# Prompt attention with values as the stationary operand and split probabilities as the moving one

## The chip, the cores and the metric

The kernel runs on one core of a Trainium2 chip. The metric is the time of one execution in microseconds (us), as the device measures it. Engines are named as the profile names them: PE is TensorE's products, PEld its weight loads, DVE is VectorE, ACT is ScalarE, POOL is GpSimd, SP issues transfers.

## The reference

One inference step of a decoder layer with two groups of heads, attention (8 query heads, 2 key and value heads, head size 64) and retention, for a prompt of 1024 rows and 8 sample rows. The change touches only the prompt's attention. For each block of 128 queries three branches are computed and mixed by gates:

```python
def attend_shared(q, k, v, dist, valid, rel_bias):
    ...
    logits = jnp.einsum('bqhgd,bkhd->bqhkg', qg, k).astype(jnp.float32) * ATTN_SCALE + bias.astype(jnp.float32)[None]
    p = masked_softmax(logits, valid[None, :, None, :, None])
    o = jnp.einsum('bqhkg,bkhd->bqhgd', p.astype(v.dtype), v)
    return o.reshape(b, nq, NSA_HEADS, HEAD_DIM), p
...
def nsa_combine(gates, o_c, o_s, o_w):
    return gates[..., 0:1] * o_c + gates[..., 1:2] * o_s + gates[..., 2:3] * o_w
```

The branches are compressed keys (32 of them), selected blocks (16 blocks of 64 at most, which for 1024 rows is all of them, so a full causal attention) and a sliding window of 512.

## The kernel before

The program is a row of stages with a barrier on all engines between them: normalising, projection, compression, the sample's attention, the prompt's attention (`attend_prompt`), output projection. Only `attend_prompt` is changed. No scheduler orders it: each engine has its own written list of work, and the engines meet through semaphores.

Queries are taken in 8 tiles `t` of 128 rows. A tile is a row of 17 units: one compressed unit `c` for all heads, then for each of 8 heads a full unit `f` of `t + 1` key blocks (128 keys each) and a window unit `w` of `min(t, 4) + 1` blocks. A unit goes through these steps:

- `score` (PE, L1822 and L1823): query block times keys, the keys in a high and a low part, to PSUM banks 0 to 3, two banks for each of two units in turn.
- `bias` (DVE, L1740): logits plus bias strip into `unit_logits`, and the row minimum of the negated logits.
- `exp` (ACT, L1695): exponential in place, with the row sum read out behind it.
- `turn` (PE, L1834): a transpose for each key block, up to four to a chunk, into bank 4 or 5 in turn.
- `keep`: the chunk is copied from PSUM into `unit_pt`, even chunks on ACT (L1704), odd ones on DVE (L1681).
- `weigh` (PE, L1855): for each key block the turned probabilities are loaded as weights and 64 columns of values move; a product in full precision, which the profile shows as two instructions. Results lie with the queries in the partitions, banks 6 and 7.

The order is a software pipeline by unit: in step `i` PE scores unit `i`, turns unit `i - 3` and weighs unit `i - 5` (`LB, LE, LC, LT, LP = 1, 2, 3, 3, 5`), and DVE and ACT follow with lags of their own. At the end of a tile DVE divides by the sums and applies the gates (`tile_end`, L1769 to L1776), and GpSimd adds the branches (L1669), multiplies by the gate path (L1672), and the rows are written to memory. The next stage reads them.

Of the kernel before, what the change touches and what calls it, by code (L numbers as in the profile page):

```python
# [18 lines left out]
F32R = mybir.dt.float32r  # L19
# [1554 lines left out]
def attend_prompt(nc, s, io):  # L1574

    RL, RP = 5, 3
    m = Memory(nc, s.x_region)  # L1580
    full = m.put("bias_full", [P, H, T])
    wide = m.put("bias_window", [P, H, WIN + P])
    short = m.put("bias_short", [P, H, 2 * NBP])
    lg = m.put("unit_logits", [P, RL, T])
    pt = m.put("unit_pt", [P, RP, T])
    yt = m.put("y_tile", [P, 2, 512])
    zt = m.put("z_tile", [P, 2, 512])
    parts = m.put("branch_tiles", [P, 2, 2, 512])
# [3 lines left out]
    hot = Memory(nc, s.x_region + 4 * H * T + 4 * H * (WIN + P) + 4 * H * 2 * NBP).put("one_hot2", [33, NBP * P])  # L1592
    units = []
    for t in range(TT):
        units.append((t, "c", 0, 2))
        for h in range(H):
            units += [(t, "f", h, t + 1), (t, "w", h, min(t, WIN // P) + 1)]
    n_u = len(units)
    per_tile = 1 + 2 * H
    chunks = []  # L1600
    first_chunk = []
    for u, (_, _, _, n) in enumerate(units):
        first_chunk.append(len(chunks))
        chunks += [(u, b0, min(4, n - b0)) for b0 in range(0, n, 4)]
    first_chunk.append(len(chunks))
    by_act = [k % 2 == 0 for k in range(len(chunks))]
    n_by = lambda k, act: sum(1 for j in range(k) if by_act[j] == act)
    fulls = lambda u: u // per_tile
    HALF = T // 2

    LB, LE, LC, LT, LP = 1, 2, 3, 3, 5
    in_turn = lambda u: 0 <= u < n_u

    with ExitStack() as ctx:
        sem = s.semaphore
        small_in, near_in, short_out, short_kept = sem("a_small_in"), sem("near_in"), sem("short_out"), sem("short_kept")
        far_in, wide_ready = sem("far_in"), sem("wide_ready")
        z_in = [sem(f"z_in{b}") for b in range(2)]
        scored, biased, exped, c_ready = sem("scored"), sem("biased"), sem("exped"), sem("c_ready")
        turned, kept_v, kept_a = sem("a_turned"), sem("kept_v"), sem("kept_a")  # L1620
        weighed, c_used, tile_used = sem("weighed"), sem("c_used"), sem("tile_used")
# [29 lines left out]
        def _(pool):  # L1651
# [5 lines left out]
            pool.wait_ge(near_in, 16 * H)  # L1657
            pool.wait_ge(far_in, 16 * H)
            nc.gpsimd.tensor_copy(wide[:], full[:, :, T - WIN - P:T]).then_inc(wide_ready, 1)
            pool.wait_ge(wide_ready, 1)  # L1660
            nc.gpsimd.affine_select(out=wide[:, :, 0:P], in_=wide[:, :, 0:P], compare_op=ALU.is_gt, fill=MASK, base=0,
                                    pattern=[[0, H], [1, P]], channel_multiplier=-1).then_inc(wide_ready, 1)
            pool.wait_ge(wide_ready, 2)
            for t in range(TT):
                y = yt[:, t % 2, :]
                pool.wait_ge(c_used, t + 1)
                pool.wait_ge(tile_used, t + 1)
                for j in range(2):
                    nc.gpsimd.tensor_tensor(y, y, parts[:, t % 2, j, :], ALU.add).then_inc(y_added, 1)  # L1669
                    pool.wait_ge(y_added, 2 * t + j + 1)  # L1670
# [4 lines left out]
        def keep(k, engine_wait, copy, done):  # L1675

            u, b0, n = chunks[k]
            engine_wait(turned, k + 1)
            if u >= RP:
                engine_wait(weighed, u - RP + 1)  # L1680
            copy(pt[:, u % RP, P * b0:P * b0 + P * n], s.ps[:, 4 + k % 2, 0:P * n]).then_inc(done, 1)  # L1681

        @block.scalar
        def _(act):
            def exp(u):
                t, br, h, n = units[u]
                if br == "c":
                    act.wait_ge(c_ready, fulls(u) + 1)
                    nc.scalar.activation(lg[:, u % RL, 0:H * NBP], lg[:, u % RL, 0:H * NBP], ACT.Exp, scale=-1.0).then_inc(exped, 1)
                else:  # L1690
                    at = S_FW + 2 * H * (t % 2) + (0 if br == "f" else H) + h
                    act.wait_ge(biased, u + 1)
                    if t >= 2 and h == 0:
                        act.wait_ge(tile_used, t - 1)
# [3 lines left out]
            for i in range(n_u + LP):  # L1698
                if in_turn(i - LE):
                    exp(i - LE)  # L1700
                if in_turn(i - LT):
                    for k in range(first_chunk[i - LT], first_chunk[i - LT + 1]):
                        if by_act[k]:
                            keep(k, act.wait_ge, lambda out, in_: nc.scalar.activation(out, in_, ACT.Copy), kept_a)  # L1704

        @block.vector
        def _(dve):
# [5 lines left out]
            gate = lambda t, j: view(s.gates[:, t, j:j + 1], [3, H])  # L1713

            def bias(u):
                t, br, h, n = units[u]
                dve.wait_ge(scored, u + 1)
                if u >= RL:
                    dve.wait_ge(turned, first_chunk[u - RL + 1])
# [13 lines left out]
                else:  # L1733
                    if P * t == HALF and h == 0:
# [4 lines left out]
                    strip = full[:, h, T - P * n:T] if br == "f" or P * n <= WIN else wide[:, h, :]  # L1739
# [3 lines left out]
            def c_sums(u):  # L1743

                dve.wait_ge(exped, u + 1)
# [6 lines left out]
                step(tt(st[:, 72:80], st[:, 72:80], gate(units[u][0], 0), ALU.mult))  # L1752
                sync()

            def c_out(u):
                t = units[u][0]
                dve.wait_ge(weighed, u + 1)
                if t >= 2:
                    dve.wait_ge(y_out[t % 2], 16 * (t // 2))
                tt(heads(yt[:, t % 2, :]), heads(s.ps[:, 7, :]), per_head(72), ALU.mult).then_inc(c_used, 1)  # L1760

            def tile_end(t):

                u_last = per_tile * (t + 1) - 1
                c, r = S_FW + 2 * H * (t % 2), S_SCALE + 2 * H * (t % 2)
# [373 lines left out]
```

## Time and profile before

| | us |
|---|---|
| median of 3 runs (lowest, highest) | 1324.47 (1321.66, 1330.68) |
| span of the profiled execution | 1317.0 |
| the prompt's attention, first compressed bias to the end of the last scaling | 903.11 to 1181.98 |
| PE busy, of the span | 1094.8 (83%) |
| DVE, ACT, POOL busy, of the span | 490.0, 303.3, 207.8 |

No time of its own is given for the profiled execution beside its span; the median of the runs lies 7.5 us above that span. A busy engine is one that executes something; matmuls overlap in the engine's pipe, so pitches are read from starts in the timeline, not from the mean duration of one.

### The profile page before, as it was taken

The numbers are of one execution on the slowest core, as the hardware profiler recorded it, in microseconds if no ns is written. First come the engines' busy times: TensorE is split into PE (matmuls) and PEld (weight loads), VectorE is DVE, ScalarE is ACT, GpSimd is POOL, SyncE is SP. The second block draws the span as 40 slices with busy tenths as digits, with TensorE's granted clock in tenths as the row PEclk, the third lists the DMA queues.
The fourth block names the chain that finished last, engine by engine and source line by source line (L and its number), as shares of the span: only waits on it lengthen the run. The fifth ranks groups of instructions, "written<-read, shape, count | busy, mean of one in ns | idle before, by whom it ended". The sixth has DMA issues, their size and how long they took to land. (4 is left out here: it accounts for less than half of the span.)

```text
span 1317.0 us, 17629 instructions
## 1 busy us (share of the span) xinstructions
PE 1094.8 (83%) x6114; PEld 913.0 (69%) x6114; DVE 490.0 (37%) x1076; ACT 303.3 (23%) x713; POOL 207.8 (16%) x224
## 2 busy tenths in 40 slices
PE   6799887789899999923957556959999999985999
PEld 3578676677677887713946313958899999984876
DVE  5432323315221535521042235003666656633221
ACT  5210211112022323210000001003554454442110
POOL 3122112222000111241022530001211101100000
PEclk9999887889899999965678767556999999996999
DMA  5607100003322120047024852022100000006422
GB/s 176 163 1 208 65 1 1 0 0 108 144 76 97 43 87 17 0 72 143 14 70 123 171 169 61 1 79 83 33 18 17 17 1 17 9 1 239 138 78 68
DMA packets 99764, 92.63 MB, mean 70 GB/s; under 512 B 35856, under 2 KB 74320, under 8 KB 99536
## 3 DMA queue, kind: packets, MB, share of 16 engines
q1 hardware_dynamic: 80096, 75.30, 19.2%
q0 software_dynamic: 3504, 7.71, 2.5%
q10 hardware_dynamic: 16076, 8.50, 2.4%
q8 instruction: 49, 0.80, 0.3%
q14 instruction: 39, 0.32, 0.1%
HBM read 76.89 MB, written 23.49 MB: 76 GB/s over the span
## 5 line engine op out<-in xcount | busy, mean ns | idle before, releaser
L808 PE MATMUL ps<-w_high,x_high 128*128 128x512 f32 (+3 forms) x576 | 228.4, 397 | 12.6 <-PEq L128 7.3
L809 PE MATMUL ps<-w_low,x_high 128*128 128x512 f32 (+3 forms) x576 | 224.1, 389 | 0.0
L810 PE MATMUL ps<-w_high,x_low 128*128 128x512 f32 (+3 forms) x576 | 224.0, 389 | 0.0
L808 PEld LDWEIGHTS ps<-w_high,x_high 128*128 128x128 f32 (+1 forms) x576 | 105.7, 184 | 41.8 <-issue 10.0
L1855 PE MATMUL ps<-v_nat,unit_pt 128*128 128x64 f32 x1056 | 132.4, 269 | 0.0
L1855 PEld LDWEIGHTS ps<-v_nat,unit_pt 128*128 128x128 f32 x1056 | 128.8, 193 | 0.0
L810 PEld LDWEIGHTS ps<-w_high,x_low 128*128 128x128 f32 (+1 forms) x576 | 104.8, 182 | 29.1
L809 PEld LDWEIGHTS ps<-w_low,x_high 128*128 128x128 f32 (+1 forms) x576 | 105.2, 183 | 27.5
L1695 ACT ACTIVATE unit_logits<-unit_logits,a_stats 128x640 f32<-128x640 f32 (+7 forms) x128 | 92.9, 727 | 12.3 <-DVE a_stats L1740 11.9
L1681 DVE COPY unit_pt<-ps 128x512 f32<-128x512 f32 (+3 forms) x100 | 53.1, 531 | 92.1 <-PE ps L1834 91.7
L1834 PE MATMUL ps<-ident,unit_logits 128*128 128x128 f32 x544 | 84.7, 278 | 0.0
L473 POOL TENSOR_TENSOR stats<-stats,small 128x8 f32<-128x8 f32 (+3 forms) x35 | 40.4, 1153 | 237.4 <-DVE stats L687 221.2
L1822 PE MATMUL ps<-k_high,q_stack 128*128 128x512 f32 (+3 forms) x192 | 74.8, 389 | 2.4 <-DVE a_stats L1740 2.0
L1704 ACT ACTIVATE unit_pt<-ps 128x512 f32<-128x512 f32 (+3 forms) x100 | 45.2, 452 | 116.7 <-PE ps L1834 116.2
L1131 DVE TENSOR_TENSOR kcs<-ps,pe_t 128x512 f32<-128x512 f32 x32 | 29.6, 1024 | 102.6 <-PE ps L1154 102.6
L1834 PEld LDWEIGHTS ps<-ident,unit_logits 128*128 128x128 f32 x544 | 63.3, 142 | 4.1
L1154 PE MATMUL ps<-ident,raw_pages 128*128 128x128 f32 x128 | 24.7, 353 | 47.0 <-DMA raw_pages<-in_cache_cmp_k 40.8
L1740 DVE CUSTOM_DVE_ANT_0 unit_logits<-ps,bias_full 128x128 f32<-128x128 f32 (+7 forms) x96 | 62.5, 662 | 1.3 <-DVE branch_tiles L1776 0.8
L1823 PE MATMUL ps<-k_low,q_stack 128*128 128x512 f32 (+3 forms) x192 | 61.8, 345 | 0.0
L1669 POOL TENSOR_TENSOR y_tile<-y_tile,branch_tiles 128x512 f32<-128x512 f32 x16 | 20.4, 1275 | 251.9 <-DVEq L1778 251.3
L2003 PE MATMUL ps<-w_high,x_high 128*128 128x512 f32 (+1 forms) x144 | 58.3, 405 | 0.3 <-DVE w_low L1951 0.3
L2005 PE MATMUL ps<-w_high,x_low 128*128 128x512 f32 (+1 forms) x144 | 57.5, 399 | 0.0
(281 smaller groups left out, 1635.0 us busy)
## 6 DMA issues: line engine op xcount, KB each, us to landing
w_raw<-in_w_in SPq DMA_DIRECT2D x56, 256.0 KB, 4.9
tmp_skew<-tmp_table SPq DMA_DIRECT2D x8, 576.0 KB
x_tile<-in_x_prompt SPq DMA_DIRECT2D x8, 512.0 KB
bias_full<-tmp_skew SPq DMA_DIRECT2D x16, 256.0 KB, 3.3
y_rows_in<-tmp_y SPq DMA_DIRECT2D x8, 512.0 KB
x_rows<-in_x_prompt SPq DMA_DIRECT2D x16, 256.0 KB
out_y_prompt<-out_rows SPq DMA_DIRECT2D x16, 256.0 KB
w_raw<-in_w_out SPq DMA_DIRECT2D x12, 256.0 KB, 5.7
```

The source lines that it names most:

```text
L808: nc.tensor.matmul(out, s.xh[:, k, rows], s.wh[:, k, 0:w], start=(k == 0), stop=False)
L809: nc.tensor.matmul(out, s.xh[:, k, rows], s.wl[:, k, 0:w], start=False, stop=False)
L810: ins = nc.tensor.matmul(out, s.xl[:, k, rows], s.wh[:, k, 0:w], start=False, stop=(k == KT - 1))
L1681: copy(pt[:, u % RP, P * b0:P * b0 + P * n], s.ps[:, 4 + k % 2, 0:P * n]).then_inc(done, 1)
L1695: nc.scalar.activation(lg[:, u % RL, 0:P * n], lg[:, u % RL, 0:P * n], ACT.Exp, scale=-1.0, bias=st[:, S_MIN + u % RL:S_MIN + u % RL + 1], ...
L1740: nc.vector.tensor_tensor_reduce(out=lg[:, u % RL, 0:P * n], in0=pair[:, 0:P * n], in1=strip, scale=-1.0, scalar=-FLOOR, op0=ALU.add, op1= ...
L1822: nc.tensor.matmul(out, q(h), s.kh[:, j, h // G, k0 + c:k0 + c + w], start=True, stop=False)
L1823: last = nc.tensor.matmul(out, q(h), s.kl[:, j, h // G, k0 + c:k0 + c + w], start=False, stop=True)
L1834: last = nc.tensor.transpose(s.ps[:, 4 + k % 2, P * b:P * b + P], lg[:, u % RL, P * (b0 + b):P * (b0 + b) + P], s.ident[:])
L1855: last = nc.tensor.matmul(s.ps[:, 6 + j, HD * h:HD * h + HD], pt[:, u % RP, P * b:P * b + P], s.v[:, j, t + 1 - n + b, HD * (h // G):HD * ...
L2003: nc.tensor.matmul(to, yh[:, k, rows], s.wh[:, k, :], start=(k == 0), stop=False)
L2005: ins = nc.tensor.matmul(to, yl[:, k, rows], s.wh[:, k, :], start=False, stop=(k == KT - 1))
```

## The change

- Two heads that share their keys and values form a pair, and a pair's branch is one item; a tile is the compressed item and 8 items, in the order full 01, full 23, window 01, window 23, then the same for heads 4 to 7. An item has one unit for each head through `score`, `bias` and `exp`.
- The values are split once at the start into a high part and the rest (`v_high_low`, 64 columns each, side by side). They become the stationary operand.
- `turn` puts two key blocks of both heads into one bank, 512 columns (256 for a last odd block). ACT copies the chunk as the high part (`keep_high`), then DVE subtracts it from the bank for the low part (`keep_low`), one chunk after the other, always on these two engines.
- `weigh` runs two chunks behind `turn`: for each key block two products of 256 columns in the reduced number form, high and low probabilities, on the same values. The result has the value columns in the partitions: high values' share in the upper 64, low values' in the lower 64.
- Two pairs of a branch are one group. Its result is copied by ACT (`keep_turned`), turned back by four transposes (a chunk of kind `o` in the same two banks), and DVE scales it by sums and gates (`keep_o`). GpSimd adds four slices a tile in place of two.
- The separate window bias table is dropped; its masked block becomes 128 more columns of `bias_full`.
- The pipeline is by item: in item `j` the engines score, bias and exponentiate the heads of item `j + 1` between the chunks of item `j`.

```diff
+    RL, RP = 6, 4
...
+    items = []
     for t in range(TT):
+        items.append((t, "c", None, 2))
+        for kv in range(HKV):
+            for br in "fw":
+                for pair in (2 * kv, 2 * kv + 1):
+                    items.append((t, br, pair, (t if br == "f" else min(t, WIN // P)) + 1))
+    n_items = len(items)
+    per_tile = 1 + 2 * H // 2
+    units, units_of = [], []
+    for j, (t, br, pair, n) in enumerate(items):
+        units_of.append([len(units) + e for e in range(1 if br == "c" else 2)])
+        units += [(j, None)] if br == "c" else [(j, 2 * pair), (j, 2 * pair + 1)]
...
+    chunks, chunks_of = [], []
+    for j in range(n_items + 3):
+        first = len(chunks)
+        if j < n_items:
+            t, br, _, n = items[j]
+            chunks += [("c", j, 0, 2)] if br == "c" else [("m", j, b0, min(2, n - b0)) for b0 in range(0, n, 2)]
+        if closes(j - 2):
+            chunks.append(("o", j - 2, 0, 4))
+        chunks_of.append(list(range(first, len(chunks))))
...
+            def keep_high(k):
+                kind, j, b0, nb = chunks[k]
+                act.wait_ge(turned, k + 1)
...
+                    slot = low_no[k] - 1
+                    if slot >= RP:
+                        old = low_no.index(slot - RP + 1)
+                        act.wait_ge(weighed, high_no[old])
+                    nc.scalar.activation(ph[:, slot % RP, 0:2 * P * nb], s.ps[:, 4 + k % 2, 0:2 * P * nb], ACT.Copy).then_inc(kept_high, 1)
+
+            def keep_turned(j):
+                og, g = group_of(j), o_before(j)
+                act.wait_ge(weighed, high_no[last_chunk[units_of[j][1]]])
+                if g >= 2:
+                    act.wait_ge(turned, next(k for k, c in enumerate(chunks) if c[0] == "o" and o_no[k] == g - 1) + 1)
+                nc.scalar.activation(ot[:, g % 2, :], s.ps[:, 6 + og % 2, :], ACT.Copy).then_inc(ot_kept, 1)
+
+            exp(0)
+            for j in range(n_items + 3):
+                nxt = units_of[j + 1] if j + 1 < n_items else []
+                for e, k in enumerate(chunks_of[j]):
+                    if chunks[k][0] != "o":
+                        keep_high(k)
+                    if e < len(nxt):
+                        exp(nxt[e])
+                for u in nxt[len(chunks_of[j]):]:
+                    exp(u)
+                if closes(j - 1):
+                    keep_turned(j - 1)
...
+            def keep_low(k):
+                kind, j, b0, nb = chunks[k]
+                slot = (low_no[k] - 1) % RP
+                dve.wait_ge(kept_high, high_no[k])
+                tt(pl[:, slot, 0:2 * P * nb], s.ps[:, 4 + k % 2, 0:2 * P * nb], f32(ph[:, slot, 0:2 * P * nb]), ALU.subtract).then_inc(kept_low, 1)
+
+            def keep_o(k):
+                _, j, _, _ = chunks[k]
+                t, br, pair, _ = items[j]
+                at, b = sums_at(j, G * (pair // 2)), "fw".index(br)
+                scale = S_SCALE + 2 * H * (t % 2) + H * b + G * (pair // 2)
+                dve.wait_ge(exped, units_of[j][1] + 1)
+                if t >= 2:
+                    dve.wait_ge(y_ready, t - 1)
+                step(nc.vector.reciprocal(st[:, scale:scale + G], st[:, S_FW + at:S_FW + at + G]))
+                sync()
+                step(tt(st[:, scale:scale + G], st[:, scale:scale + G], gate(t, 3 * G * (pair // 2) + 1 + b, G), ALU.mult))
+                sync()
+                dve.wait_ge(turned, k + 1)
+                tt(parts[:, t % 2, b, G * (pair // 2):G * (pair // 2) + G, :], view(s.ps[:, 4 + k % 2, 0:1], [P, G], [1, P]),
+                   view(st[:, scale:scale + 1], [1, G], [0, P]), ALU.mult).then_inc(kept_o, 1)
...
+            bias(0)
+            for j in range(n_items + 3):
+                nxt = units_of[j + 1] if j + 1 < n_items else []
+                for e, k in enumerate(chunks_of[j]):
+                    if e < len(nxt):
+                        bias(nxt[e])
+                    if chunks[k][0] == "m":
+                        keep_low(k)
+                    if chunks[k][0] == "o":
+                        keep_o(k)
+                for u in nxt[len(chunks_of[j]):]:
+                    bias(u)
...
+            def turn(k):
+                kind, j, b0, nb = chunks[k]
+                if k >= 2:
+                    before = chunks[k - 2][0]
+                    if before == "m":
+                        pe.wait_ge(kept_low, low_no[k - 2])
+                    elif before == "c":
+                        pe.wait_ge(kept_high, high_no[k - 2])
+                    else:
+                        pe.wait_ge(kept_o, o_no[k - 2])
+                bank = s.ps[:, 4 + k % 2, :]
+                if kind == "o":
+                    pe.wait_ge(ot_kept, o_no[k])
+                    for b in range(4):
+                        last = nc.tensor.transpose(bank[:, P * b:P * b + P], ot[:, (o_no[k] - 1) % 2, P * b:P * b + P], s.ident[:])
+                else:
+                    pe.wait_ge(exped, units_of[j][-1] + 1)
+                    for b in range(nb):
+                        for e, u in enumerate(units_of[j]):
+                            at = P * (len(units_of[j]) * b + e)
+                            last = nc.tensor.transpose(bank[:, at:at + P], lg[:, u % RL, P * (b0 + b):P * (b0 + b) + P], s.ident[:])
+                last.then_inc(turned, 1)
...
-                j = 0 if br == "f" else 1
-                for b in range(n):
-                    last = nc.tensor.matmul(s.ps[:, 6 + j, HD * h:HD * h + HD], pt[:, u % RP, P * b:P * b + P],
-                                            s.v[:, j, t + 1 - n + b, HD * (h // G):HD * (h // G) + HD], start=(b == 0), stop=(b == n - 1))
+                pe.wait_ge(kept_low, low_no[k])
+                slot = (low_no[k] - 1) % RP
+                out = s.ps[:, 6 + og % 2, 256 * (pair % 2):256 * (pair % 2) + 256]
+                for b in range(nb):
+                    v = vhl[:, "fw".index(br), key_block(j, b0 + b), pair // 2, :]
+                    cols = slice(2 * P * b, 2 * P * b + 2 * P)
+                    nc.tensor.matmul(out, v, ph[:, slot, cols], start=(b0 + b == 0), stop=False)
+                    last = nc.tensor.matmul(out, v, pl[:, slot, cols], start=False, stop=(b0 + b == n - 1))
...
-            for i in range(n_u + LP):
-                if in_turn(i):
-                    score(i)
-                if in_turn(i - LT):
-                    turn(i - LT)
-                if in_turn(i - LP):
-                    weigh(i - LP)
+            n_weighed = 0
+            score(0)
+            for j in range(n_items + 3):
+                nxt = units_of[j + 1] if j + 1 < n_items else []
+                for e, k in enumerate(chunks_of[j]):
+                    if e < len(nxt):
+                        score(nxt[e])
+                    while j >= n_items and n_weighed < k:
+                        weigh(n_weighed)
+                        n_weighed += 1
+                    turn(k)
+                    if n_weighed == k - 2:
+                        weigh(k - 2)
+                        n_weighed += 1
+                for u in nxt[len(chunks_of[j]):]:
+                    score(u)
```

VectorE in tile 1 (two key blocks), before: `unit_pt` holds turned probabilities, `a_stats` minima and sums; the full head's and window head's bias steps (L1740 and its read-out) with a copy behind two of them.

```order
L1740 ISA unit_logits,a_stats<-ps,bias_full 128x256
L1740 ISA a_stats 128x1
L1740 ISA unit_logits,a_stats<-ps,bias_full 128x256
L1740 ISA a_stats 128x1
L1681 COPY unit_pt<-ps 128x256
```

The same place now, an item whose chunk list has a chunk `m` and a chunk `o` (the bias steps are L1791, `pt_low` is the low part of the probabilities).

```order
L1791 ISA unit_logits,a_stats<-ps,bias_full 128x256
L1791 ISA a_stats 128x1
L1798 TENSOR_TENSOR pt_low<-ps,pt_high 128x512
L1791 ISA unit_logits,a_stats<-ps,bias_full 128x256
L1791 ISA a_stats 128x1
L1808 RECIPROCAL a_stats<-a_stats 128x4
L1810 TENSOR_TENSOR a_stats<-a_stats,gates 128x4
L1813 TENSOR_TENSOR branch_tiles<-ps,a_stats 128x512
```

The subtraction, which waits for ScalarE's copy of the same chunk, now stands between the bias steps of the next item's two heads, and the scaling of a turned result behind the second.

TensorE in tile 1, before: one unit's score, the turn of the unit three before, the product of the unit five before (`v_nat` are the values).

```order
L1822 MATMUL ps<-k_high,q_stack 128x256
L1823 MATMUL ps<-k_low,q_stack 128x256
L1834 MATMUL ps<-ident,unit_logits 128x128 x2
L1855 MATMUL ps<-v_nat,unit_pt 128x64 x2
L1822 MATMUL ps<-k_high,q_stack 128x256
```

The same place now: first head's score, the turn, the product of the chunk two before, second head's score, the turn of a finished group's result.

```order
L1885 MATMUL ps<-k_high,q_stack 128x256
L1886 MATMUL ps<-k_low,q_stack 128x256
L1915 MATMUL ps<-ident,unit_logits 128x128 x4
L1943 MATMUL ps<-pt_high,v_high_low 128x256
L1944 MATMUL ps<-pt_low,v_high_low 128x256
L1943 MATMUL ps<-pt_high,v_high_low 128x256
L1944 MATMUL ps<-pt_low,v_high_low 128x256
L1885 MATMUL ps<-k_high,q_stack 128x256
L1886 MATMUL ps<-k_low,q_stack 128x256
L1909 MATMUL ps<-ident,o_turned_p 128x128 x4
```

One turn now serves both heads and waits for both exponentials; the product behind it belongs to the item just before, and no later unit's score stands between this turn and the next item's turn but those of the next item itself.

## Rows read from the trace of the kernel before

**Rows 1.** Windows by tile: length; busy PE, PEld, DVE, ACT, POOL; granted clock; DMA.
```profile
core 0 of [0], span 1317.0 us
...
903.11:918.04 14.93, 13.97 (x91) 12.69 (x91) 8.55 (x49) 8.30 (x38) 0.00 (x0) 0.76 0.00 0
918.04:938.41 20.37, 18.65 (x144) 17.90 (x144) 13.67 (x54) 12.05 (x44) 3.84 (x3) 0.92 0.09 28
938.41:963.18 24.77, 23.24 (x182) 21.98 (x181) 16.81 (x55) 13.53 (x39) 3.83 (x3) 1.00 0.08 22
963.18:995.27 32.09, 31.44 (x245) 28.95 (x245) 20.51 (x54) 17.60 (x44) 3.83 (x3) 1.00 0.06 17
995.27:1181.98 186.71, 184.16 (x1474) 174.82 (x1473) 110.51 (x252) 90.16 (x199) 15.34 (x12) 1.00 0.04 11
```

**Rows 2.** Groups by line: L1855; then source view of L1834 (ns min/median/max).
```profile
L1855 PE MATMUL ps<-v_nat,unit_pt 128*128 128x64 f32 x1056 | 132.4, 269 | 0.0
...
L1834 PE MATMUL ps<-ident,unit_logits x544: 270/273/435, 905.5 to 1176.3; 128*128 128x128 f32 x182
```

**Rows 3.** Timeline, tiles 1, 3 and 7: start us, duration us, engine, line.
```profile
928.78 0.28 PE L1823 MATMUL ps<-k_low,q_stack 128*128 128x256 f32 x1
...
928.90 0.38 PE L1834 MATMUL ps<-ident,unit_logits 128*128 128x128 f32 x2
...
929.31 0.42 DVE L1681 COPY unit_pt<-ps 128x256 f32<-128x256 f32 x1 [0.69 <-PE ps L1834]
...
980.18 0.60 PE L1834 MATMUL ps<-ident,unit_logits 128*128 128x128 f32 x4
...
1140.35 1.90 PE L1855 MATMUL ps<-v_nat,unit_pt 128*128 128x64 f32 x16
```

**Rows 4.** Groups by shape of VectorE in the stage: busy us, mean ns.
```profile
L1681 DVE COPY unit_pt<-ps 128x512 f32<-128x512 f32 x48 | 33.2, 691 | 48.4 <-PE ps L1834 48.3
...
L1740 DVE CUSTOM_DVE_ANT_0 unit_logits<-ps,bias_full 128x512 f32<-128x512 f32 x16 | 10.9, 686 | 0.6 <-DVE branch_tiles L1776 0.3
...
L1740 DVE CUSTOM_DVE_ANT_0 unit_logits<-ps,bias_full 128x1024 f32<-128x1024 f32 x8 | 9.7, 1215 | 0.0
...
L1740 DVE CUSTOM_DVE_ANT_0 unit_logits<-ps,bias_full 128x640 f32<-128x640 f32 x8 | 6.5, 816 | 0.0
L1740 DVE CUSTOM_DVE_ANT_0 unit_logits<-ps,bias_full 128x256 f32<-128x256 f32 x16 | 6.2, 419 | 0.3 <-DVE branch_tiles L1776 0.3
...
L1740 DVE CUSTOM_DVE_ANT_0 unit_logits<-ps,bias_full 128x128 f32<-128x128 f32 x16 | 4.2, 284 | 0.2
...
L1769 DVE RECIPROCAL a_stats<-a_stats 128x16 f32<-128x16 f32 x8 | 2.0, 244 | 0.0
```

**Rows 5.** Groups by shape of ScalarE, then its timeline in tile 1.
```profile
L1695 ACT ACTIVATE unit_logits<-unit_logits,a_stats 128x640 f32<-128x640 f32 x40 | 32.9, 822 | 3.8 <-DVE a_stats L1740 3.5
...
L1704 ACT ACTIVATE unit_pt<-ps 128x512 f32<-128x512 f32 x40 | 23.9, 597 | 52.7 <-PE ps L1834 52.7
L1695 ACT ACTIVATE unit_logits<-unit_logits,a_stats 128x512 f32<-128x512 f32 x16 | 11.4, 713 | 1.7 <-DVE a_stats L1740 1.7
...
L1695 ACT ACTIVATE unit_logits<-unit_logits,a_stats 128x1024 f32<-128x1024 f32 x8 | 9.1, 1141 | 0.1
...
L1695 ACT ACTIVATE unit_logits<-unit_logits,a_stats 128x128 f32<-128x128 f32 x16 | 6.2, 392 | 2.0 <-DVE a_stats L1740 2.0
L1704 ACT ACTIVATE unit_pt<-ps 128x256 f32<-128x256 f32 x12 | 4.6, 384 | 9.4 <-PE ps L1834 9.4
...
930.50 0.50 ACT L1695 ACTIVATE unit_logits<-unit_logits,a_stats 128x256 f32<-128x256 f32 x1
...
930.90 0.19 ACT L1695 ACTIVATION_READ_ACCUMULATOR unit_logits<-unit_logits,a_stats 128x1 f32 x1
```

**Rows 6.** Timeline at the stage's end: VectorE, then GpSimd.
```profile
1180.69 1.29 DVE L1776 TENSOR_TENSOR branch_tiles<-ps,a_stats 128x512 f32<-128x512 f32 x2 [3.37 <-PE ps L1855]
1182.21 2.60 POOL L1669 TENSOR_TENSOR y_tile<-y_tile,branch_tiles 128x512 f32<-128x512 f32 x2 [40.42 <-DVEq L1778]
```

More of the change, by code:

```diff
@@ L1591, in attend_prompt @@
     assert m.at <= 229368, m.at
-    hot = Memory(nc, s.x_region + 4 * H * T + 4 * H * (WIN + P) + 4 * H * 2 * NBP).put("one_hot2", [33, NBP * P])
-    units = []
+    zt = Memory(nc, s.rq_region + 4 * H * T).put("z_tile", [P, 2, 512])
+    hot = Memory(nc, s.x_region + 4 * H * (T + P) + 4 * H * 2 * NBP).put("one_hot2", [33, NBP * P])
+    items = []
     for t in range(TT):
-        units.append((t, "c", 0, 2))
-        for h in range(H):
-            units += [(t, "f", h, t + 1), (t, "w", h, min(t, WIN // P) + 1)]
@@ new lines, in attend_prompt @@
+    chunks, chunks_of = [], []
[7 more added lines that the diff above has]
+        chunks_of.append(list(range(first, len(chunks))))
+    upto = lambda kinds, k: sum(1 for c in chunks[:k + 1] if c[0] in kinds)
+    high_no = [upto("mc", k) for k in range(len(chunks))]
@@ L1609, in attend_prompt @@
+    low_no = [upto("m", k) for k in range(len(chunks))]
+    o_no = [upto("o", k) for k in range(len(chunks))]
+    last_chunk = {}
+    for k, (kind, j, _, _) in enumerate(chunks):
+        if kind != "o":
+            for u in units_of[j]:
+                last_chunk[u] = k
+    o_before = lambda j: sum(1 for i in range(j) if closes(i))
     HALF = T // 2
-    LB, LE, LC, LT, LP = 1, 2, 3, 3, 5
-    in_turn = lambda u: 0 <= u < n_u
     with ExitStack() as ctx:
@@ L1673, in _, with sums_at @@
                 pool.wait_ge(y_ready, t + 1)
[L1675 to L1681, printed above, removed]
+        def sums_at(j, head):
+            t, br, _, _ = items[j]
+            return 2 * H * (t % 2) + (0 if br == "f" else H) + head
         @block.scalar
@@ L1733, in bias @@
                 else:
-                    if P * t == HALF and h == 0:
+                    if P * t == HALF and head == 0:
                         if br == "f":
@@ L1805, in score @@
             def score(u):
-                t, br, h, n = units[u]
+                j, head = units[u]
+                t, br, _, n = items[j]
                 if u >= 2:
@@ L1824, in score @@
                 last.then_inc(scored, 1)
-            def turn(u):
-                pe.wait_ge(exped, u + 1)
-                for k in range(first_chunk[u], first_chunk[u + 1]):
-                    if k >= 2:
-                        j = k - 2
-                        pe.wait_ge(kept_a if by_act[j] else kept_v, n_by(j, by_act[j]) + 1)
-                    _, b0, n = chunks[k]
-                    for b in range(n):
-                        last = nc.tensor.transpose(s.ps[:, 4 + k % 2, P * b:P * b + P], lg[:, u % RL, P * (b0 + b):P * (b0 + b) + P], s.ident[:])
-                    last.then_inc(turned, 1)
@@ new lines, in weigh @@
+            def weigh(k):
+                kind, j, b0, nb = chunks[k]
+                if kind == "o":
+                    return
+                t, br, pair, n = items[j]
+                og = group_of(j)
+                if og >= 2 and b0 == 0 and (br == "c" or pair % 2 == 0):
+                    old = og - 2
+                    if old % 5 == 0:
+                        pe.wait_ge(c_used, old // 5 + 1)
+                    else:
+                        pe.wait_ge(ot_kept, 4 * (old // 5) + old % 5)
+                if kind == "c":
+                    pe.wait_ge(kept_high, high_no[k])
```

162 lines of the change are left out of this document (68 added, 94 removed).

## Prediction

> **What bounds the kernel now.** I read the stretches by query tile first [rows 1], cut at the starts of the compressed unit's bias step, then the groups of TensorE, then VectorE and ScalarE by shape, then the timeline for pitches. In all five stretches of the attention stage TensorE is the busy engine: 184.2 of 186.7 us in tiles 4 to 7, 31.4 of 32.1 in tile 3, still 14.0 of 14.9 in tile 0. VectorE has 110.5 and ScalarE 90.2 of the 186.7. So TensorE is the bound of the stage and the other two follow it with slack. The largest single TensorE group is the one the change replaces: 1056 products of 64 columns, L1855 [rows 2]. Sixteen of them stand in 1.90 us, the last one's own 0.27 included [rows 2, 3], which is a pitch of 0.108 us: 116 us with the pipe's ends, some 114 without. The granted clock is 1.00 from tile 2 on, 0.76 in tile 0 and 0.92 in tile 1 [rows 1].
>
> **What the change takes from TensorE.** 264 pairs of key block and head pair (4 pairs x (36 full + 30 window blocks)) now take two products of 256 columns each, 528 in place of 1056. No row shows them, but the score product of 256 columns in the same number form does: L1823 starts at 928.78 and the transposes behind it at 928.90 [rows 3], so 0.12 us. 528 x 0.12 = 63 us. Below, 0.108 (the pitch of the products removed) would give 57; above, the 0.20 by which a first such product precedes the second would give 106. I take 63. Turning the results back adds 32 turns of four transposes; four take 0.60 us, the last one's own 0.27 included, so a pitch of 0.11 [rows 2, 3]: 128 x 0.11 = 14 us. The turning of the probabilities keeps its 528 transposes. TensorE's own work thus falls by 114 - 63 - 14 = 37 us.
>
> **What it gives to the others.** VectorE copied half of the chunks, up to four blocks wide; now it subtracts for each of 152 chunks (112 of 512 columns, 40 of 256), and ScalarE copies each. With 0.69 us for 512 from PSUM [rows 4] and 0.42 for 256 [rows 3] the subtractions are 77 + 17 = 94 us, against the copies VectorE makes now: 33 us for 48 of 512 columns [rows 4], some 20 for 52 narrower ones. The 32 scalings of turned results take a reciprocal (0.24, [rows 4]), a small product and a 512 wide product (1.29 for two, [rows 6]); with the two waits on VectorE's own steps 1.15 us each, 37 us in place of some 10. VectorE's sum goes from 170 us (the five windows, [rows 1]) to 170 - 53 - 10 + 94 + 37, about 240 us of a 279 us stage.
>
> **The new chain is what decides.** A chunk of both heads is turned, then copied (ScalarE), then subtracted (VectorE), and only then may its bank be turned into again and its product start. And VectorE's order puts the second head's bias of the next item behind the first subtraction of this one, ScalarE's exponential follows that, and the next item's first turn waits for both heads' exponentials. So each item has a closed loop: turn, copy, subtract, bias, exponential. Before, turns ran three units behind the scores and products five, and nothing closed like this. I sum the loop from rows: turn 0.38 (two blocks) or 0.60 (four) [rows 3]; copy 0.38 or 0.60 [rows 5]; subtract 0.42 or 0.69 [rows 3, 4]; bias 0.28, 0.42, 0.69 for 1, 2, 4 blocks [rows 4]; exponential 0.39, 0.50, 0.71 [rows 5] plus 0.10, as its accumulator read ends 0.09 behind it; five hand-overs of 0.04 each (928.90 + 0.38 to 929.31 is 0.03, [rows 3]) = 0.2.
> One block (tile 0): 0.38 + 0.38 + 0.42 + 0.28 + 0.49 + 0.2 = 2.16 us an item. Two (tile 1): 0.60 + 0.60 + 0.69 + 0.42 + 0.60 + 0.2 = 3.11. Four (tile 3): 0.60 + 0.60 + 0.69 + 0.69 + 0.81 + 0.2 = 3.58. Three lies between, 3.35.
> Where an item is one chunk (tiles 0 and 1) there is a second hold: ScalarE's copy of a finished group stands ahead of the next item's copy and waits for a product that TensorE issues behind the next item's turn. That is the product's issue (0.24 or 0.48), its end (0.2) and a 0.6 copy, less the transposes' tail: 0.8 or 1.0 us, four times a tile.
> The compressed unit I price at 5 us a tile: sixteen small products, four dependent VectorE steps, exponential, turn, copy, and then both heads' bias and exponential one after another before the next turn. TensorE's part alone, about 2.8 us (16 x 0.11, a turn, two products), bounds it below; 7 is above, with every step in series.
>
> Tile 0: 5 + 8 x 2.16 + 4 x 0.8 = 25.4, before 14.9: **+10.4**. Tile 1: 5 + 24.9 + 4.1 = 34.0, before 20.4: **+13.6**. Tile 2: 5 + 26.8 = 31.8, before 24.8: **+7.0**. Tile 3: 5 + 28.6 + 4 x 0.4 (the scaling pushes the next bias back) = 35.2, before 32.1: **+3.1**.
>
> **Tiles 4 to 7.** Here I followed one item through the orders of the three engines. Five blocks (three chunks), from the start of its first turn: copy to 1.26, subtract to 1.95, bias (0.82, [rows 4]) to 2.8; ScalarE, with the first head's exponential between, copies chunk 2 until 2.8, then the second exponential (0.82 + 0.10, [rows 5]) until 3.75, and only then chunk 3 until 4.1; VectorE subtracts that until 4.5 and the next bias ends at 5.3, where the next subtraction begins instead of 1.26: 4.05 us. An item with a scaling needs 1.15 more: 5.2, mean 4.6. Eight blocks (bias 1.22, exponential 1.14): by the same path 6.05 without and 7.65 with the scaling, whose turn waits for the third chunk's subtraction: mean 6.85. Six and seven: 5.4 and 6.2. The sum: 20 items of five blocks x 4.6 = 92, 4 x (5.4 + 6.2 + 6.85) = 74, compressed 4 x 5 = 20, the last groups' way out 4.5: 190, before 186.7: **+3.6**. TensorE's 37 us are not lost in an account; they become waits, because VectorE's and ScalarE's part of each item is as long as TensorE's was.
>
> **The rest.** GpSimd adds four slices a tile in place of two; two took 2.60 [rows 6]. For seven tiles that lies under the next tile, for the last it is +2.6. The split of the values (one copy, one subtraction of 2048 columns) lies under the wait for the one-hot table and 64 small products ahead of the first score; uncovered it would cost some 5. The sum is 10.4 + 13.6 + 7.0 + 3.1 + 3.6 + 2.6 = **40 us**. **Clock:** a transpose takes 0.27 at 2.4 and 0.435 at 1.2 GHz [rows 2]. In tiles 0 and 1 TensorE would work 40 to 45% of each loop; the stage starts at the lower level, and I take it to stay there through these two tiles: 8 x 0.27 and 8 x 0.47 (the turns alone, four at twice the pitch) = **+6**. Together +46: the profiled span goes from 1317 to 1363, and the median of the runs, which lies 7.5 above that span, from 1324.5 to 1370.
>
> **Rivals.** *Faster: TensorE stays the bound.* If the orders overlap so well that only TensorE's work counts, the stage falls by 37 and the tail adds 2.6: 1290. For it: TensorE's busy share of 98 to 99% from tile 3 on [rows 1]. Its weight loads stand at 174.8 of 186.7 us [rows 1], and half of L1855's go. The Trainium skill (Perfetto Trace Analysis, Identifying the Most-Contended Engine) says that this share of weight loads, rather than of products, tells how far TensorE is from its limit, and to work on the most contended engine first; by that rule the time comes out at 1290. Against: the closed loops of tiles 0 to 3 are single instructions in series and don't care how busy TensorE is. It decides only if the bias of the second head did not stand behind the subtraction, and in the order it does. Chance 0.04.
> *Late tiles at TensorE's floor.* TensorE's work for tiles 4 to 7 is 3.7 us for five blocks, 4.2, 4.9 and 5.7 for six to eight, 0.45 a scaling, 2.8 a compressed unit: 156 us with the way out, 34 below my 190. Then the early tiles' loss and the late gain nearly cancel: 1336, within 1% of before. Chance 0.13.
> *Clock down through tile 3.* TensorE's work doubles to 4.65 us an item in tile 2 and 6.0 in tile 3, above both loops (3.35, 3.78): another +28, 1398. For it: the clock is at 0.76 and 0.92 in the first two tiles already. Against: tile 2 has 1.00 although VectorE's tile end leaves TensorE idle [rows 1]. Chance 0.12.
>
> **How the numbers follow.** The forecast has the remaining 0.71; its own range, from the bounds on the compressed unit (8 x -2.2 to +2) and on the products, is 1350 to 1390. Reaching towards the rivals on both sides until 0.2 is left out: 1342 to 1400. A measurement of this kernel tells about 1% (13 us) from no change. Faster by more: the first rival, 0.04. Within: the second, 0.13. Slower: 0.83.
>
> **What would show it.** In the changed profile TensorE should be busy for well under 90% of tiles 0 to 3, waiting there for ScalarE's exponentials (L1716); one item of tile 1 should take some 3.1 us from turn to turn; a 256 column product should pitch at 0.12; VectorE should be the engine with the least idle time in tiles 4 to 7, near 240 us over the stage. I am wrong if the late tiles shrink by more than 10 us (my path through three in-order engines is then too pessimistic), or if ScalarE and VectorE need more than 0.1 us to hand over, which 64 items of five hand-overs would turn into another 15 to 20 us.

## The result, and the profile after

The changed kernel takes 1340.9 us (median of four runs, 1336.6 to 1341.9) against 1323.6 for the one before on the same chip: ratio 1.012, interval 1.0094 to 1.0147. It is slower, by 17 us and not by 46: 1 us below the range that I gave. The profiled span is 1339.1 us.

The same cut as [rows 1], by query tile from the start of the compressed unit's bias step (L1775; tile 0 to 3, then tiles 4 to 7), in the changed kernel:
```profile
core 0: us, PE busy (x) PEld busy (x) DVE busy (x) ACT busy (x) POOL busy (x), PEclk, DMA share, GB/s
901.64:928.19 26.55, 20.65 (x89) 18.92 (x90) 11.63 (x54) 11.93 (x44) 0.00 (x0) 0.50 0.00 0
928.19:956.87 28.68, 20.29 (x129) 18.25 (x129) 17.50 (x61) 16.02 (x46) 6.37 (x5) 0.86 0.06 19
956.87:985.90 29.03, 23.51 (x160) 20.56 (x159) 22.20 (x68) 19.71 (x54) 6.38 (x5) 0.95 0.07 20
985.90:1018.32 32.42, 27.36 (x194) 23.42 (x195) 27.16 (x69) 24.26 (x56) 6.42 (x5) 1.00 0.05 17
1018.32:1202.30 183.98, 162.02 (x1160) 142.98 (x1159) 147.77 (x324) 125.26 (x260) 25.77 (x20) 1.00 0.04 11
```
Against [rows 1] tiles 0 to 3 are longer by 11.6, 8.3, 4.3 and 0.3 us, tiles 4 to 7 shorter by 2.7. TensorE is busy for 71 to 84% of tiles 0 to 3 and 88% of the others, where it was at 92 to 99. VectorE's five windows sum to 226 us (I had put 240), and with 80% of tiles 4 to 7 it is not, as I had it, the engine with the least idle time there: TensorE still is. So no engine is full any more; the three wait for each other. Of the waits of the stage, those that make up the loop (901.64 to 1202.30; engine, line, what it waited for, us in total, times, longest):
```profile
ACT pt_high L1732 <- PE ps L1915: 55.4, 64, 2.8
DVE pt_low L1798 <- ACT pt_high L1732: 49.1, 68, 3.5
PE ps L1915 <- ACT unit_logits L1716: 28.1, 30, 2.0
PEld ps L1915 <- DVE pt_low L1798: 22.6, 34, 1.8
ACT unit_logits L1716 <- DVE a_stats L1791: 20.1, 47, 2.3
```
That is the loop of the prediction, link by link: turn (L1915), copy (L1732), subtraction (L1798), bias (L1791), exponential (L1716), turn. One turn of it in tile 1, from the timeline (start, duration, and in brackets the idle time before):
```profile
947.38 0.63 PE L1915 MATMUL ps<-ident,unit_logits 128*128 128x128 f32 x4 [0.46 <-ACT unit_logits L1716]
...
948.04 0.60 ACT L1732 ACTIVATE pt_high<-ps 128x512 fp32r<-128x512 f32 x1 [0.81 <-PE ps L1915]
...
948.67 0.69 DVE L1798 TENSOR_TENSOR pt_low<-ps,pt_high 128x512 fp32r<-128x512 f32 x1 [0.72 <-ACT pt_high L1732]
...
949.74 0.51 ACT L1716 ACTIVATE unit_logits<-unit_logits,a_stats 128x256 f32<-128x256 f32 x1 [0.61 <-DVE a_stats L1791]
...
950.48 0.30 PE L1915 MATMUL ps<-ident,unit_logits 128*128 128x128 f32 x1 [1.53 <-ACT unit_logits L1716]
```
From turn to turn 3.10 us; the prediction had 3.11. GpSimd's way out has four additions in place of the two of [rows 6]:
```profile
1202.47 5.28 POOL L1692 TENSOR_TENSOR y_tile<-y_tile,branch_tiles 128x512 f32<-128x512 f32 x4 [31.26 <-DVE branch_tiles L1813]
```

### The profile page after: what moved, and what is told of

It reads as the page before. It is cut to its first block and busy times, and to the rows that moved or that the text cites. A ratio compares the mean times of both kernels' runs of the same rounds, so it can differ in the third digit from the quotient of the medians.

```text
span 1339.1 us, 17035 instructions
## 1 busy us (share of the span) xinstructions
PE 1083.3 (81%) x5714; PEld 886.0 (66%) x5714; DVE 546.1 (41%) x1193; ACT 361.3 (27%) x806; POOL 224.7 (17%) x240
## 5 line engine op out<-in xcount | busy, mean ns | idle before, releaser
L1915 PE MATMUL ps<-ident,unit_logits 128*128 128x128 f32 x544 | 92.1, 287 | 36.2 <-ACT unit_logits L1716 28.1
L1798 DVE TENSOR_TENSOR pt_low<-ps,pt_high 128x512 fp32r<-128x512 f32 (+1 forms) x152 | 93.4, 620 | 52.4 <-ACT pt_high L1732 49.1
L1716 ACT ACTIVATE unit_logits<-unit_logits,a_stats 128x640 f32<-128x640 f32 (+7 forms) x128 | 93.9, 734 | 21.9 <-DVE a_stats L1791 20.1
L1915 PEld LDWEIGHTS ps<-ident,unit_logits 128*128 128x128 f32 x544 | 61.6, 144 | 52.5 <-issue 23.3
L1732 ACT ACTIVATE pt_high<-ps 128x512 fp32r<-128x512 f32 (+1 forms) x152 | 80.5, 534 | 56.4 <-PE ps L1915 55.4
L1791 DVE CUSTOM_DVE_ANT_0 unit_logits<-ps,bias_full 128x640 f32<-128x640 f32 (+7 forms) x128 | 89.4, 701 | 6.6 <-PE ps L1886 5.6
L1692 POOL TENSOR_TENSOR y_tile<-y_tile,branch_tiles 128x512 f32<-128x512 f32 x32 | 41.0, 1281 | 258.7 <-DVE branch_tiles L1813 256.9
L1943 PE MATMUL ps<-pt_high,v_high_low 128*128 128x256 f32 x264 | 84.0, 337 | 0.0
L1131 DVE TENSOR_TENSOR kcs<-ps,pe_t 128x512 f32<-128x512 f32 x32 | 29.7, 1025 | 104.1 <-PE ps L1154 104.1
L1944 PE MATMUL ps<-pt_low,v_high_low 128*128 128x256 f32 x264 | 70.8, 287 | 0.0
L1885 PE MATMUL ps<-k_high,q_stack 128*128 128x512 f32 (+3 forms) x192 | 67.4, 352 | 0.8 <-DVE a_stats L1791 0.7
L523 ACT ACTIVATE w_high<-w_raw 128x512 fp32r<-128x512 f32 (+1 forms) x56 | 33.1, 608 | 100.4 <-PE ps L810 98.3
```

The source lines that it names most:

```text
L1716: nc.scalar.activation(lg[:, u % RL, 0:P * n], lg[:, u % RL, 0:P * n], ACT.Exp, scale=-1.0, bias=st[:, S_MIN + u % RL:S_MIN + u % RL + 1], ...
L1732: nc.scalar.activation(ph[:, slot % RP, 0:2 * P * nb], s.ps[:, 4 + k % 2, 0:2 * P * nb], ACT.Copy).then_inc(kept_high, 1)
L1791: nc.vector.tensor_tensor_reduce(out=lg[:, u % RL, 0:P * n], in0=pair[:, 0:P * n], in1=strip, scale=-1.0, scalar=-FLOOR, op0=ALU.add, op1= ...
L1798: tt(pl[:, slot, 0:2 * P * nb], s.ps[:, 4 + k % 2, 0:2 * P * nb], f32(ph[:, slot, 0:2 * P * nb]), ALU.subtract).then_inc(kept_low, 1)
L1885: nc.tensor.matmul(out, q(head), s.kh[:, br_no, head // G, k0:k0 + w], start=True, stop=False)
L1915: last = nc.tensor.transpose(bank[:, at:at + P], lg[:, u % RL, P * (b0 + b):P * (b0 + b) + P], s.ident[:])
```

## The experiments

My theory: the order of the three engines closes a loop through them in every item, and that costs the time. Rivals: the split's own work costs it, wherever it stands (work); TensorE's low clock does (clock); turning the results back does. The table gives the lengths between the ends of a tile's last scaling (L1813, in the kernel before L1776, start plus duration from the timeline; tile 0 from the first bias step), which stay comparable where the order moves, and the median with its ratio to the kernel before, which was measured again beside them.

| kernel | tile 0 | 1 | 2 | 3 | 4 to 7 | us | ratio |
|---|---|---|---|---|---|---|---|
| before | 21.2 | 20.8 | 26.3 | 33.4 | 177.2 | 1323.6 | 1 |
| changed | 34.9 | 29.8 | 30.4 | 34.5 | 171.2 | 1340.9 | 1.012 (1.009 to 1.015) |
| biases first | 30.8 | 25.9 | 29.6 | 33.4 | 180.0 | 1342.2 | 1.012 (1.006 to 1.018) |
| exponentials first too | 32.2 | 29.7 | 36.3 | 41.7 | 227.6 | 1408.9 | 1.063 (1.056 to 1.069) |
| two items ahead | 32.1 | 24.6 | 28.6 | 32.0 | 171.3 | 1328.5 | 1.003 (1.000 to 1.007) |
| both | 33.9 | 30.2 | 38.5 | 42.2 | 221.5 | 1407.5 | 1.062 (1.056 to 1.069) |
| bank freed | 34.9 | 30.1 | 31.4 | 34.3 | 171.8 | 1343.4 | 1.014 (1.009 to 1.018) |
| bank freed, two ahead | 32.2 | 25.4 | 28.7 | 32.8 | 170.0 | 1326.8 | 1.003 (1.000 to 1.006) |
| no low part | 33.0 | 24.6 | 26.2 | 30.3 | 144.0 | 1299.1 | 0.981 (0.977 to 0.985) |
| no turning back | 36.0 | 36.1 | 33.1 | 35.3 | 167.5 | 1350.9 | 1.021 (1.016 to 1.025) |
| new order | 30.2 | 22.5 | 28.7 | 33.5 | 156.2 | 1310.9 | 0.991 (0.987 to 0.994) |
| no compressed unit | 34.9 | 30.6 | 28.3 | 31.1 | 154.1 | 1318.9 | 0.995 (0.992 to 0.998) |
| tile 0 busier | 30.1 | 29.5 | 30.4 | 34.5 | 171.2 | 1336.6 | 1.009 (1.006 to 1.011) |
| new order, tile 0 busier | 28.1 | 22.5 | 27.9 | 32.2 | 156.2 | 1307.2 | 0.989 (0.986 to 0.992) |

**Biases first.** On TensorE and VectorE both heads of the next item stand ahead of this item's chunks:
```
-                for e, k in enumerate(chunks_of[j]):
-                    if e < len(nxt):
-                        bias(nxt[e])
+                for u in nxt:
+                    bias(u)
+                for e, k in enumerate(chunks_of[j]):
```


> Order alone: TensorE's scores and VectorE's biases of both heads of the next item stand ahead of this item's first chunk; ScalarE keeps its order. Closed loop (the second bias behind the subtraction costs the time): an item of tile 1 goes from 3.1 to some 2.4 us, tiles 0 to 3 lose 2, 6, 5 and 4 us, total about 1324 us, ratio 1.000. Work rival (the added copies, subtractions and turns cost it wherever they stand): 1337 to 1341, ratio 1.011. Clock rival (TensorE at the lower level sets tiles 0 and 1): these two tiles unchanged, about 1332.


Tiles 0 to 3 became shorter by 4.1, 3.9, 0.7 and 1.1 us (part of tile 0's is the clock, 0.98 from 920 on, where the changed kernel has it only after 930), but tiles 4 to 7 became longer by 8.8, and the total did not move. An item of tile 1 without a scaling takes 2.39 us from turn to turn, as expected, one with a scaling 2.8 to 2.9:
```profile
942.88 0.63 PE L1913 MATMUL ps<-ident,unit_logits 128*128 128x128 f32 x4 [0.80 <-ACT unit_logits L1716]
...
945.27 0.63 PE L1913 MATMUL ps<-ident,unit_logits 128*128 128x128 f32 x4 [0.33 <-ACT unit_logits L1716]
```
The total was missed and came out where the work rival had it: in the late tiles the first subtraction stands behind two biases of 0.82 to 1.22 us, and the next turn waits longer for it (1020 to 1180; the changed kernel, then this one):
```profile
PEld ps L1915 <- DVE pt_low L1798: 10.1, 22, 1.0
...
PEld ps L1913 <- DVE pt_low L1798: 23.7, 33, 1.5
```

**Exponentials first too.** The same edit on ScalarE (`for u in nxt: exp(u)` ahead of `keep_high`).


> The order of the run before, and ScalarE's two exponentials of the next item ahead of its copies as well. Closed loop: no turn waits for an exponential behind a copy any more; tiles 1 to 3 lose another 4, 2 and 1 us: about 1317, ratio 0.995; above it if the first copy of a late item, now behind two exponentials, is waited for. Work rival: 1337 to 1341. Clock rival: tiles 0 and 1 as in the changed kernel.


I expected a gain, and moving ScalarE's exponentials as well cost 67 us. Tile 2 of this kernel:
```profile
976.71 0.62 ACT L1716 ACTIVATE unit_logits<-unit_logits,a_stats 128x384 f32<-128x384 f32 x1 [2.62 <-DVE a_stats L1789]
...
977.33 0.60 ACT L1716 ACTIVATE unit_logits<-unit_logits,a_stats 128x384 f32<-128x384 f32 x1
...
977.92 0.85 ACT L1732 ACTIVATE pt_high<-ps 128x512 fp32r<-128x512 f32 x2
978.53 1.02 DVE L1796 TENSOR_TENSOR pt_low<-ps,pt_high 128x512 fp32r<-128x512 f32 x2 [1.38 <-ACT pt_high L1732]
...
979.28 0.66 PE L1911 MATMUL ps<-ident,unit_logits 128*128 128x128 f32 x4 [1.27 <-DVE pt_low L1796]
```
The chunk was turned at 976.26, but its copy stands behind two exponentials that wait for two biases, and starts at 977.92: bias, bias, exponential, exponential, copy, subtraction now all lie in series, and the next turn needs the bank. I had opened one loop and closed a longer one.

**Two items ahead, alone and with both orders.**
```
-                nxt = units_of[j + 1] if j + 1 < n_items else []
+                nxt = units_of[j + 2] if j + 2 < n_items else []
```


> The order within an item stays as in the changed kernel, but scores, biases and exponentials run two items ahead in place of one. Closed loop: it is opened in all tiles; tiles 0 to 3 lose 3, 10, 7 and 5 us and tiles 4 to 7 come down towards TensorE's own 156 us, by 15 to 25: 1290 to 1300, ratio 0.98. Work rival: late tiles stay within 5 us of 184, the total at 1335 to 1341. Clock rival: tiles 0 and 1 keep their 55 us, about 1310.

> Two items ahead, and both heads' scores, biases and exponentials ahead of the item's first chunk. Closed loop: nothing is left of the loop in either part, so the same as the run with two items ahead, within 5 us; slower than that by 5 to 10 where copies stand behind two exponentials of eight blocks (tile 7). Work rival: 1335 to 1341.


Alone it takes 12.2 us from tiles 0 to 3 and nothing from tiles 4 to 7, where I had expected 15 to 25. So in the early tiles it was the loop through the next item's exponentials; in the late ones it is not. With the exponentials ahead of the copies the lookahead buys nothing (1407.5 against 1408.9 us), so that loop does not run through the next item.

**Bank freed, alone and two ahead.** The late tiles' next suspect: the turned bank is held through copy and subtraction.
```
-   tt(pl[...], s.ps[:, 4 + k % 2, ...], f32(ph[...]), ALU.subtract)
+   tt(pl[...], full[:, 0, HALF:...], f32(ph[...]), ALU.subtract)
-                    if before == "m":
-                        pe.wait_ge(kept_low, low_no[k - 2])
```


> VectorE's subtraction of each chunk keeps its size and place, but reads the bias strip in place of the turned bank (the low part is not that of the probabilities), so that TensorE may turn into the bank again behind the copy. Bank hold (in tiles 4 to 7 a turned bank is held through copy and subtraction, and TensorE waits for it): tiles 4 to 7, 171 us between the ends of their results in the changed kernel, go to 155 to 162, tiles 0 to 3 stay, total 1325 to 1331. Work rival (VectorE's and ScalarE's own work sets the late tiles): 168 to 171, total 1336 to 1341.

> The run with scores two items ahead and the run with the freed bank together. Bank hold: both gains add, 12 in tiles 0 to 3 and 10 to 15 in tiles 4 to 7: about 1316. Work rival: as with two items ahead alone, 1326 to 1331.


No gain alone, and with two items ahead 1326.8 us, where the work rival had it. But this does not clear the subtraction. The wait of the turn (10.1 us above) is gone, and the product that stands directly behind the turn now waits for the same subtraction (1020 to 1180 of the run with the freed bank):
```profile
PEld ps L1941 <- DVE pt_low L1798: 8.5, 18, 0.9
```

**No low part; no turning back.**


> The changed kernel without the low part of the probabilities: no subtraction, no second product, and the bank is free behind the copy (the sum lacks the low part). Closed loop in tiles 0 to 3: it is shorter by the subtraction, 0.42 to 0.69 an item, so 3 to 5 us a tile; tiles 4 to 7 lose 20 or more: total 1300 to 1306. If the added work isn't what costs: 1330 or above.

> The changed kernel without turning the results back (the scaling reads the group's bank as it is, the outputs are not turned). Turning back was priced at 14 us of TensorE, and with its copies and hand-overs 0.8 to 1.15 us for each of 32 groups. Bank hold and closed loop: 32 chunks fewer in the ring and no second hold, 10 to 15 us less, 1326 to 1330. Turning back as the main cost: 1318 or below. No part in it: 1336 to 1341.


The low part, its subtraction and second product, is worth 42 us, 27 of them in tiles 4 to 7. That takes out work and a link of the loop at once, so it does not tell the two apart. Without turning back the kernel was slower, which prices nothing: the edit also moves the scaling ahead of the second head's bias, and so into the loop, and the clock stays at 0.50 until 940. Tile 1 of this kernel:
```profile
948.71 0.69 DVE L1794 TENSOR_TENSOR pt_low<-ps,pt_high 128x512 fp32r<-128x512 f32 x1 [1.73 <-ACT pt_high L1730]
...
949.72 0.69 DVE L1808 TENSOR_TENSOR branch_tiles<-ps,a_stats 128x512 f32<-128x512 f32 x1
950.33 0.41 DVE L1787 CUSTOM_DVE_ANT_0 unit_logits<-ps,bias_full 128x256 f32<-128x256 f32 x1
...
952.83 0.69 DVE L1794 TENSOR_TENSOR pt_low<-ps,pt_high 128x512 fp32r<-128x512 f32 x1 [1.73 <-ACT pt_high L1730]
```
From subtraction to subtraction 4.12 us, against the 3.10 of the loop without a scaling in it. What the turning back costs is left open.

**New order.** Two items ahead; on TensorE and VectorE both heads ahead of the first chunk with one or two chunks, ahead of chunks 0 and 2 with three or four; on ScalarE both exponentials behind the copies with one or two chunks, one behind the second copy and one behind the last with three or four.
```
+    places = lambda j: {1: ((0, 0), (1, 1)), 2: ((0, 0), (2, 2)), 3: ((0, 2), (2, 3)), 4: ((0, 2), (2, 4))}[...]
```
(Positions of the two heads among the chunks, counted from 0: TensorE and VectorE, then ScalarE.)


> Two items ahead, and each engine in another order within an item: TensorE and VectorE take both heads of the item to come ahead of the first chunk in tiles 0 to 3 and one ahead of chunk 1, one ahead of chunk 3 from tile 4 on; ScalarE copies two chunks, then one exponential, copies on, then the other. Chain through three orders (what sets a late tile is where copies, exponentials, subtractions and biases stand, not how many there are): tiles 4 to 7 go from 171 to about 159, tile 1 to 22, total 1311 to 1316, ratio 0.992. Work rival (the engines' work sets them): 168 to 171 in tiles 4 to 7, 1325 to 1330.


Tiles 4 to 7 come to 156.2 and the total to 1310.9, faster than both kernels, with every instruction of the changed one. Work alone can't be what made the change slower. Which of the moved steps did it in the late tiles is not separated; two items ahead without them left these at 171.3. TensorE and VectorE in two stretches of tiles 4 to 7:
```profile
1000.00:1080.00 80.00, 75.11 (x557) 69.82 (x556) 68.49 (x159) 60.51 (x133) 12.90 (x10) 0.98 0.05 15
1080.00:1160.00 80.00, 75.00 (x544) 67.99 (x542) 69.54 (x150) 58.38 (x119) 12.88 (x10) 1.00 0.03 11
```
TensorE at 94%, VectorE at 86 to 87.

**No compressed unit** in tiles 2 to 7 (`if t < 2: items.append((t, "c", None, 2))`).


> The changed kernel without the compressed unit in tiles 2 to 7 (that branch is left out of their results), to price it. As the prediction had it, 5 us a tile: 30 us less, 1310. As the tiles' lengths now suggest, 2.2 to 3.4 us a tile: 13 to 20 less, 1320 to 1327.


22 us less, between the 30 of the prediction and my 13 to 20: 2.0 in tile 2, 3.4 in tile 3, 17.1 in tiles 4 to 7 or 4.3 each. A mean of 3.7, not 5.

**Tile 0 busier, alone and with the new order.**
```
+                    if items[j][0] == 0:
+                        for b in range(4):
+                            nc.tensor.transpose(bank[:, P * b:P * b + P], s.ident[:], s.ident[:])
                     pe.wait_ge(exped, units_of[j][-1] + 1)
```


> Four more transposes ahead of each turn of tile 0, while TensorE waits for the exponentials (their results are overwritten). Clock rival: if the busier TensorE gets its full clock inside tile 0, that tile goes from 34.9 to some 30 us, total 1336. If the clock stays at 0.50 there: up to 8 x 0.87 us more, 1341 to 1348.

> The last order and the additional transposes in tile 0 together. Clock rival: the full clock comes inside tile 0 here too, 3 to 5 us less than the order alone, 1306 to 1308, ratio 0.987. If the additional transposes now stand on the path, since TensorE is the busier engine with two items ahead: tile 0 as long or up to 4 us longer, 1311 to 1315.


More work made tile 0 shorter, by 4.8 us; with tile 0 as in the changed kernel the runs with the bank freed and without the compressed unit have 34.9 there too. By the total alone (intervals 1.006 to 1.011 and 1.009 to 1.015) it would not be settled. The windows from 910, first the changed kernel, then this one:
```profile
910.00:920.00 10.00, 7.82 (x35) 7.07 (x34) 4.83 (x22) 4.71 (x18) 0.00 (x0) 0.50 0.00 0
920.00:930.00 10.00, 9.42 (x46) 9.26 (x46) 4.63 (x21) 4.51 (x17) 0.00 (x0) 0.50 0.00 0
```
```profile
910.00:920.00 10.00, 7.81 (x55) 6.83 (x56) 4.73 (x23) 5.14 (x19) 0.00 (x0) 0.95 0.00 0
920.00:930.00 10.00, 8.06 (x63) 6.93 (x61) 6.90 (x31) 6.15 (x21) 0.00 (x0) 1.00 0.00 0
```
The granted clock goes to its 2.4 GHz level between 910 and 920, and in the changed kernel only after 930. With the new order the stage is 4.4 us shorter again (266.8 from the first bias to the last scaling, against 271.2), and the total 1307.2 is the best of all; its ratio overlaps with that of the new order alone, so by the runs the difference between these two is not settled.

## Why the prediction was wrong

**Right: the mechanism and the loop's length.** Slower, in tiles 0 to 2, by the loop through the second head's bias; VectorE and ScalarE take in the late tiles what TensorE saves. From a tile's first scaling to its second (starts of L1813) run the two full items of heads 4 to 7: 4.90, 6.21, 6.70, 7.26 and 9.05 us in tiles 0 to 4, where my loops without a hold give 4.3, 6.2, 6.7, 7.6 and 9.2. In tile 0 the low clock makes the difference: with its full clock (tile 0 busier) the two take 4.21. The 256 column product pitched at 0.12 (947.96 to 948.08), the way out grew by 2.7 us against 2.6.

**Wrong: three terms that I added to the loop.** The tiles came to +24 us with the way out, where I had 46 with the clock, 22 less:
- "The compressed unit I price at 5 us a tile": without it the kernel is 3.7 a tile faster, so some 8 to 10 us too much in all. I took the middle of my bounds; next to a running loop part of its steps lie beside other work.
- "A second hold ... four times a tile": it comes once a tile. ScalarE's copy of the tile's first group (L1739) waits for its product, at the low clock as in the changed kernel's tile 1 and at the full one as in tile 0 of the run with tile 0 busier:
```profile
944.45 0.60 ACT L1739 ACTIVATE o_turned_p<-ps 128x512 f32<-128x512 f32 x1 [2.07 <-PE ps L1944]
...
916.61 0.60 ACT L1739 ACTIVATE o_turned_p<-ps 128x512 f32<-128x512 f32 x1 [0.77 <-PE ps L1947]
```
  The three later copies of either tile start without a wait (950.24 is one). Behind these groups a chunk `o` lies in the ring, and as the product runs two chunks behind the turns, of either kind, it is issued one item earlier; I had left the `o` chunks out of that count. Tile 1 took 28.7 us, which is eight loops (24.9) and 3.8 for the compressed unit, the hold and the low clock together, where I had added 5, 4.1 and 3.8. Tile 1 alone is 9 of the 22 us.
- The late tiles: 184.0 us for my 190. The two full items of heads 4 to 7 with six to eight blocks take 10.07, 11.54 and 12.09 where my paths gave 10.8, 12.4 and 13.7, 3.2 us in all. The rest of these tiles, compressed units included, is 5 shorter than I had it, and the stretches before the first of their scalings and behind the last are 2 longer.

The clock's 6 us were near in sum and wrong in place: tile 0 lost 4.8 by it, where I had 2.2, and tile 1, where I had 3.8, has only the 3.8 above for clock, hold and compressed unit together. About 2 of tile 0's are the next compressed unit's sixteen products, which stand between two of its turns: the two window items around them take 7.44 us at the low level and 5.26 at the full one. That tile 0 came to 26.6 by the cut of [rows 1], close to my 25.4 + 2.2, is luck: three holds that did not come stood against a clock that cost more.

The remaining 8 us of the miss are not terms: the stage began 1.5 us earlier, and the changed kernel's median lies 1.8 us above its profiled span, where I carried over 7.5. In every execution that has both numbers on record the time lies 1.6 to 2.6 us above the span, so by that most of the 7.5 came from the profiled execution of the kernel before, which was shorter than the median one.

**The rivals.** TensorE as the bound (1290) fell: in tiles 4 to 7 its weight loads went from 174.8 us [rows 1] to 143.0 and the time by only 2.7. The Trainium skill (Perfetto Trace Analysis, Identifying the Most-Contended Engine) judges TensorE's headroom by that share. Here the share went from 94 to 78% of these tiles and the time did not follow, as the prediction's rival needed it to; another order of the same instructions took 15 us off. The late tiles at their floor of 156 (by the cut of [rows 1], where they now take 184.0), which I gave 0.13, did not come either; the new order, 15 us shorter there, covers about half of the way. The rival of a low clock through tile 3 fell too: the granted clock was 0.95 in tile 2 and 1.00 in tile 3.

## What to carry to other kernels

When a chain over three in-order engines is added, draw the loop that each engine's order closes, and price that; then ask of each extra term whether it lies on the loop or beside it, before adding it. Moving a step ahead on an engine pushes back what stood there: ahead on TensorE and VectorE it gave nothing, ahead on ScalarE as well it lost 67 us, and an order chosen for each engine, with two items of lookahead, beat the kernel before. And if a change that saves the busiest engine work is slower, reorder before giving it up: here the same instructions went from 1.2% slower to 0.9% faster.

## What I had not expected of the hardware

Work added to a TensorE that waits can pay: with four added transposes a turn, tile 0 fell from 34.9 to 30.1 us, and the granted clock from 910 to 920 was 0.95 where it had been 0.50. The Trainium skill (TensorE: Matmul & The Clock Gate, What's actually happening) says that the throttled state is the default and activity releases it; this run agrees. But that the profile shows TensorE as busy does not tell the clock: ahead of the stage the changed kernel's trace has TensorE busy without a gap and a granted clock of 0.50 all the same. Its products there move 8 columns each; no run here changes them, so what keeps the clock low is not shown. Windows, then the two largest groups (820 to 860):
```profile
820.00:840.00 20.00, 20.00 (x93) 19.85 (x92) 0.00 (x0) 0.00 (x0) 0.00 (x0) 0.50 0.00 1
840.00:850.00 10.00, 10.00 (x47) 9.90 (x47) 0.00 (x0) 0.00 (x0) 0.00 (x0) 0.50 0.00 0
850.00:860.00 10.00, 10.00 (x47) 9.95 (x48) 0.00 (x0) 0.00 (x0) 0.00 (x0) 0.50 0.01 2
...
L1563 PE MATMUL ps<-pt_selected,values 128*128 128x8 f32 x97 | 21.7, 361 | 0.0
L1565 PE MATMUL ps<-pt_window,values 128*128 128x8 f32 x51 | 11.9, 361 | 0.0
```
